# Hybrid decoder layer: the split halves of 24 weight blocks are stored in the middle tiles and loaded in the last one

**Trace summary.** The page is one execution under the profiler, slowest core; times in us unless marked ns, Lnnn a source line. Parts: engine busy times, 40 slices in busy tenths (PEclk is TensorE's granted clock), DMA queues, the critical chain, the costliest instruction groups (busy, mean ns, idle before and its releaser), DMA issues.

```text
span 1366.0 us, 21237 instructions
## 1 busy us (share of the span) xinstructions
PE 1351.6 (99%) x8236; PEld 1338.2 (98%) x8236; DVE 921.5 (67%) x1637; ACT 684.0 (50%) x994; POOL 248.6 (18%) x218
## 2 busy tenths in 40 slices
PE   9999999999999999999999999999999999999997
PEld 8999999999999999999999999999999999999997
DVE  8999655669974455698744467986545689974443
ACT  7556434355664344565643345665434456653332
POOL 3004131110132211101222020112310200140001
PEclk9999999999999999999999999999999999999999
DMA  6543633346526333565353335644433366634327
GB/s 219 152 129 123 217 117 115 115 122 206 148 94 223 123 108 109 147 179 149 113 204 122 108 124 152 174 134 151 167 122 108 125 175 200 177 112 172 122 95 81
DMA packets 140692, 195.92 MB, mean 143 GB/s; under 512 B 83760, under 2 KB 100656, under 8 KB 138928
## 3 DMA queue, kind: packets, MB, share of 16 engines
q1 hardware_dynamic: 140448, 194.54, 46.8%
q10 hardware_dynamic: 144, 0.01, 0.0%
HBM read 174.91 MB, written 19.61 MB: 142 GB/s over the span
## 4 chain that ended last, share of the span: by engine, by line
PE 86%; DVE 10%; DMA 1%; issue 1%; ACT 1%; SPq 0%; DVEq 0%; ACTq 0%
PE Z L551 27%; PE Z L553 27%; PE Z L552 27%; DVE wlo L1095 2%; PE B L604 1%; PE B L682 1%; PE B L672 1%; DVE h_b L1147 1%; DVE kj L1199 0%; DVE xres L1505 0%; DVE snew L1268 0%; DMA vtm<-v_blocks 0%; PE B L581 0%; DMA wraw<-w_all 0%; ACT hhi L1050 0%
## 5 line engine op out<-in xcount | busy, mean ns | idle before, releaser
L1095 DVE TENSOR_TENSOR wlo<-wraw,whi 128x1024 fp32r<-128x1024 f32 x278 | 362.8, 1305 | 306.5 <-ACT whi L823 306.5
L551 PE MATMUL Z<-hhi,whi 128*128 128x416 f32 x1576 | 552.5, 351 | 0.0
L553 PE MATMUL Z<-hhi,wlo 128*128 128x416 f32 x1576 | 549.3, 349 | 0.0
L552 PE MATMUL Z<-hlo,whi 128*128 128x416 f32 x1576 | 549.2, 348 | 0.0
L823 ACT ACTIVATE whi<-wraw 128x1024 fp32r<-128x1024 f32 x278 | 293.3, 1056 | 413.4 <-PE Z L553 412.3
L551 PEld LDWEIGHTS Z<-hhi,whi 128*128 128x128 f32 x1576 | 296.0, 188 | 0.9 <-issue 0.8
L552 PEld LDWEIGHTS Z<-hlo,whi 128*128 128x128 f32 x1576 | 296.0, 188 | 0.5
L553 PEld LDWEIGHTS Z<-hhi,wlo 128*128 128x128 f32 x1576 | 295.9, 188 | 0.3
L553 PE MATMUL Z<-mhi,wlo 128*128 128x416 f32 x320 | 112.3, 351 | 0.0
L552 PE MATMUL Z<-mlo,whi 128*128 128x416 f32 x320 | 111.8, 349 | 0.0
L551 PE MATMUL Z<-mhi,whi 128*128 128x416 f32 x320 | 111.5, 348 | 0.0
(11 more groups left out here) (243 smaller groups left out, 1642.0 us busy)
## 6 DMA issues: line engine op xcount, KB each, us to landing
wraw<-w_all SPq DMA_DIRECT2D x278, 512.0 KB, 3.5
xin<-xT SPq DMA_DIRECT2D x4, 1664.0 KB, 8.3
yT<-xres SPq DMA_DIRECT2D x4, 1664.0 KB, 8.5
xres<-xT SPq DMA_DIRECT2D x4, 1664.0 KB, 7.3
v_blocks<-h_vt SPq DMA_DIRECT2D x80, 52.0 KB, 3.1
vtm<-v_blocks SPq DMA_DIRECT2D x20, 192.0 KB, 3.9
ktm<-k_blocks SPq DMA_DIRECT2D x20, 192.0 KB, 3.5
k_blocks<-kt SPq DMA_DIRECT2D x64, 52.0 KB, 1.9
```

The costliest lines, as they stand in the source:

```text
L551: pe.matmul(out, wh, xh, start=first, stop=False)
L552: pe.matmul(out, wh, xl, start=False, stop=False)
L553: return pe.matmul(out, wl, xh, start=False, stop=final)
L1095: dve.tensor_tensor(wlo[n % RING][:], raw(t, n)[:], whi[n % RING][:].bitcast(F32), ALU.subtract).then_inc(wlo_made, 1)
```

**Old kernel.**

- time, median of 3: 1369.21 us (1368.58 to 1369.66)
- the profiled execution's own time: 1367.73 us
- its span: 1366.0 us
- PE busy: 1351.6 us (99%)
- DVE busy: 921.5 us (67%)
- ACT busy: 684.0 us (50%)
- DMA, mean over the span: 143 GB/s, 195.92 MB
- 278 splits on DVE (`wlo`): 362.8 us, 1305 ns each
- 278 roundings on ACT (`whi`): 293.3 us, 1056 ns each

**Computes.**

```
h = _rmsnorm(x, norm_g)
z = h @ w_in
q, f, i, g_a, u, g_b, m_a, m_b = jnp.split(z, ...)
fgate = lb + (1.0 - lb) * jax.nn.sigmoid(f)
logf = jnp.log(fgate); kin = 1.0 - fgate
qf = jax.nn.silu(q) * (DK ** -0.5)
o, s_new = _hgrn2_chunked(hd(qf), hd(kin), hd(i), hd(logf), s0)
o = _rmsnorm(o, hgrn_norm_g) * jax.nn.silu(hd(g_a))
y_a = o.reshape(B, T, W_A) @ w_proj_a
pooled = _multiscale_pool(u, buf0, pos0)
mixed = jnp.einsum('btgc,gcd->btgd', pooled, w_pool)
y_b = (mixed * pool_scale * jax.nn.silu(g_b)) @ w_proj_b
merged = jax.nn.sigmoid(m_a) * y_a + jax.nn.sigmoid(m_b) * y_b
out = x + merged @ w_out
```

**Change tried.** For 24 units, the first 24 of the list (all of the heads' and the poolings'), both halves are written to a tensor in DRAM in tiles 1 to 3 (every third unit in each, so 8 a tile), right after VectorE has split them. In the last tile those units are neither loaded raw nor split: their two halves are loaded into the ring when TensorE has finished the unit that lay there, four units before. The raw blocks of units 24 to 26 are loaded ahead at the end of tile 3. Two things move from VectorE to ScalarE: `kin`, in every tile, and the second half of the masked values `vms` in the last one, whose clearing is dropped. The semaphores and the waits that only follow the new counts are cut here.

```diff
 ...
 WARM = 3
+SPLIT_KEPT = 24
 FIRST = EARLY + 2
 ...
+        w_split = nc.dram_tensor("w_split", (SPLIT_KEPT, 2, P, D), F32, kind="Internal").ap()
         k_mem = nc.dram_tensor("k_blocks", (T, P), F32, kind="Internal").ap()
 ...
             return t * SUMMED + h + 1 - (POOLED if t < TILES - 1 else 0)
+        def direct(t, n):
+
+            return t == TILES - 1 and n < SPLIT_KEPT
+
+        def stored(t, n):
+
+            return 1 <= t < TILES - 1 and n < SPLIT_KEPT and n % (TILES - 2) == t - 1
+
+        def kept_value(t, n):
+
+            return 32 * sum(1 for u in range(1, t + 1) for i in range(n % RING, NU, RING)
+                            if stored(u, i) and (u < t or i <= n))
+
+        def split_value(t, n):
+
+            return nth(t, NU, n) - (SPLIT_KEPT if t == TILES - 1 else 0)
+
         def raw(t, n):
-            return wraw0[n - RAW] if first(t) and RAW <= n < EARLY else wraw[(t * NU + n) % RAW]
+            return wraw0[n - RAW] if first(t) and RAW <= n < EARLY else wraw[(split_value(t, n) - 1) % RAW]
 ...
                             values_in(t, last, h)
                             keys_in(t, last, h)
+                    if direct(t, s):
+                        split_weights(t, s)
+                    elif stored(t, s):
+                        sp.wait_ge(wlo_made, split_value(t, s))
+                        for part, w in enumerate((whi, wlo)):
+                            sp.dma_start(w_split[s, part], w[s % RING][:].bitcast(F32)).then_inc(w_kept[s % RING], 16)
                     if first(t) and s == 9:
                         weights(t, s - 1)
-                    if (s + RAW < NU or not last) and not (first(t) and (s + RAW < FIRST or s == 8)):
+                    if (s + RAW < NU or not last) and not direct(t, s) and not (first(t) and (s + RAW < FIRST or s == 8)):
                         weights(t, s)
 ...
                 n = s + RAW
-                sp.wait_ge(wlo_made, nth(t, NU, s))
-                r = (t * NU + n) % RAW
+                if t == TILES - 2 and n >= NU:
+                    n += SPLIT_KEPT
+                sp.wait_ge(wlo_made, split_value(t, s))
+                r = (split_value(t, s) - 1) % RAW
                 sp.dma_start(wraw[r][:], w_all[n % NU]).then_inc(w_landed[r], 16)
+
+            def split_weights(t, s):
+
+                if s < RING:
+                    sp.wait_ge(acc_done, acc_ready(t - 1, *ACCS[LAST_ACC[NU - RING + s]]))
+                else:
+                    sp.wait_ge(acc_done, acc_ready(t, *ACCS[LAST_ACC[s - RING]]))
+                sp.wait_ge(w_kept[s % RING], kept_value(t, NU))
+                for part, w in enumerate((whi, wlo)):
+                    sp.dma_start(w[s % RING][:].bitcast(F32), w_split[s, part]).then_inc(w_split_landed[s % RING], 16)
 ...
                         continue
-                    pe.wait_ge(wlo_made, nth(t, NU, s))
+                    if direct(t, s):
+                        pe.wait_ge(w_split_landed[s % RING], 32 * (s // RING + 1))
+                    else:
+                        pe.wait_ge(wlo_made, split_value(t, s))
                     if kind == "y":
 ...
             def split(t, n):
+                if n >= NU:
+                    t, n = t + 1, n - NU
+                if direct(t, n):
+                    return
+                if n >= RING and stored(t, n - RING):
+                    act.wait_ge(w_kept[n % RING], kept_value(t, n - RING))
                 raw_landed(act, t, n)
 ...
                             sigmoid(t, "f", h, sf[h % 2], z_sem("f", h))
+                            if h >= 2:
+                                act.wait_ge(k_made, nth(t, 2 * H, 2 * (h - 2) + 1))
+                            elif t:
+                                act.wait_ge(k_made, nth(t - 1, 2 * H, 2 * (h + 2) + 1))
+                            act.wait_ge(z_sem("f", h), z_done(t, "f", h))
+                            act.activation(kin[h % 2][:], sf[h % 2][:], ACT.Identity, bias=oml[:, h:h + 1],
+                                           scale=noml[:, h:h + 1]).then_inc(kin_made, 1)
                         if s == 4 * h + 2:
 ...
                             high_rows(vs[h // 2], vtm[0:SAMPLE, 3, :], 2).then_inc(split_v, 1)
+                        if s == 4 * h + 8 and last:
+                            act.wait_ge(split_v, 2 * h + 2)
+                            act.wait_ge(smasks, SMASKS)
+                            n = 3 * SAMPLE
+                            for b in range(4):
+                                ins = act.activation(vms[1][0:n, b, :], vs[h // 2][0:n].bitcast(F32), ACT.Copy,
+                                                     scale=bmask[0:n, 4 + b:5 + b])
+                            ins.then_inc(vms_made[1], 1)
                         if s == 4 * h + 9:
 ...
             def split(t, n):
-                dve.wait_ge(whi_made, nth(t, NU, n))
+                if n >= NU:
+                    t, n = t + 1, n - NU
+                if direct(t, n):
+                    return
+                dve.wait_ge(whi_made, split_value(t, n))
                 dve.tensor_tensor(wlo[n % RING][:], raw(t, n)[:], whi[n % RING][:].bitcast(F32),
 ...
                         counts()
-                    if s == 2 and last:
-                        for v in vms:
-                            dve.memset(v[:].bitcast(F32), 0.0)
                     if s in MIX_SLOT:
 ...
                     for h in range(H):
-                        if s == 4 * h + 1:
-                            dve.wait_ge(z_sem("f", h), z_done(t, "f", h))
-                            dve.tensor_scalar(kin[h % 2][:], sf[h % 2][:], noml[:, h:h + 1], oml[:, h:h + 1],
-                                              ALU.mult, ALU.add).then_inc(kin_made, 1)
                         if s == 4 * h + 2:
 ...
                                 n = 3 * SAMPLE
-                                for half in range(2):
-                                    dve.tensor_tensor(
-                                        vms[half][0:n], v[0:n].bitcast(F32).unsqueeze(1).broadcast_to([n, 4, P]),
-                                        bmask[0:n, 4 * half:4 * half + 4].unsqueeze(2).broadcast_to([n, 4, P]),
-                                        ALU.mult).then_inc(vms_made, 1)
+                                dve.tensor_tensor(
+                                    vms[0][0:n], v[0:n].bitcast(F32).unsqueeze(1).broadcast_to([n, 4, P]),
+                                    bmask[0:n, 0:4].unsqueeze(2).broadcast_to([n, 4, P]),
+                                    ALU.mult).then_inc(vms_made[0], 1)
                                 split(t, s + AHEAD)
 ...
```

More of the change, by code:

```diff
@@ L281, in step_kernel @@
         w_landed = [sem(f"w_landed{i}") for i in range(RAW)]
+        w_kept = [sem(f"w_kept{i}") for i in range(RING)]
+        w_split_landed = [sem(f"w_split_landed{i}") for i in range(RING)]
         w0_landed = [sem(f"w0_landed{i}") for i in range(EARLY - RAW)]
@@ L305, in step_kernel @@
         hist_kept, ybm_made, mlo_made = sem("hist_kept"), sem("ybm_made"), sem("mlo_made")
-        h32_made, hlo_made, y_made, vms_made = sem("h32_made"), sem("hlo_made"), sem("y_made"), sem("vms_made")
+        h32_made, hlo_made, y_made, vms_made = sem("h32_made"), sem("hlo_made"), sem("y_made"), [sem(f"vms_made{i}") for i in range(2)]
         lb_made, zeroed, ptmp_made = sem("lb_made"), sem("zeroed"), sem("ptmp_made")
@@ L381, in raw_landed @@
             else:
-                nth_raw = t * NU + n
+                nth_raw = split_value(t, n) - 1
                 beside = sum(1 for early in range(RAW, EARLY) if early % RAW == nth_raw % RAW)
@@ L531, in values_in @@
                 if last:
-                    sp.wait_ge(vms_made, 2 * h)
+                    for made in vms_made:
+                        sp.wait_ge(made, h)
                 sp.dma_start(vtm[:, 0:NG, :], v_mem[0:PT].rearrange("(g p) v -> p g v", p=P)).then_inc(vtm_landed, 16)
@@ L608, in small @@
                         if last:
-                            pe.wait_ge(vms_made, 2 * h + 1)
+                            pe.wait_ge(vms_made[0], h + 1)
                             sample_products(h, B7, vms[0])
@@ L615, in small @@
                         pe.wait_ge(s_made, s_value(t, last, h, NG - 1))
-                        pe.wait_ge(vms_made, 2 * h + 2)
+                        pe.wait_ge(vms_made[1], h + 1)
                         sample_products(h, B6, vms[1])
@@ L734, in tile @@
                         if i == 0:
-                            pe.wait_ge(wlo_made, nth(t, NU, s + 1))
+                            pe.wait_ge(wlo_made, split_value(t, s + 1))
                             for u in range(2):
```

**After the run.** New time over old: 1.0028, so close to no change.

The changed kernel takes 1372.45 us (median of 8 runs, 1371.49 to 1374.8) against 1368.78 us for the kernel before, a ratio of 1.0028 with a 95% interval of [1.0019, 1.0037]. It is slower by 3.7 us, where a gain of 1.8 us had been forecast.

A forecast was written before the change was run, and what follows sets the result against it. TensorE was taken to bound the kernel, 1351.6 us busy out of 1366.0. The sum was 1369.2 - 1.8, about 1367.5 us, 8 in 10 between 1364.5 and 1373.

The forecast's parts named there:

- the stores and the gate cost nothing in the middle tiles: Middle tiles: eight pairs of stores a tile and the gate on ScalarE win nothing and should cost nothing.
- start of the program stays as it is: Start and end of the program: claimed to stay as they are, with no time added or won.
- The last tile's gain: Head part of the last tile: VectorE relieved of 31 us of splits, so TensorE's 1.8 us of idle time goes.
- The fear of traffic: Last tile: values and keys queue behind megabytes or halves come late, some 2 us at four heads, 1376 us; slower 0.20.
- the 14 us that the forecast gave them: Last tile: a load of halves has three units, about 14 us, before TensorE needs it; slack expected to hold.
- its estimate of 308 GB/s at full use: DMA engines, last tile: 222 GB/s took 0.72, so full use about 308 GB/s; 327 would be asked in the busiest stretch.

**Why the prediction was wrong.**

The forecast was a gain of 1.8 us in the last tile and no cost elsewhere; the kernel became slower by 3.7 us (1372.45 against 1368.78). That this time still lies in the stated range, 1364.5 to 1373, is no merit of the mechanism: the costs that made it had been put at nothing.

**The main cause.** The loss has two parts, and neither lies in the last tile. First, in tiles 1 and 3 a pair of stores of split halves stands in the one DMA queue between a head's key stores and its key loads. It makes the last key load go out 2.16 us later (6.09 us after the key stores instead of 3.93), and TensorE, which had 0.5 us of slack there in tile 1 and 0.3 us in tile 3, stalls for 1.3 and 1.9 us; the second stall was followed by a fall of TensorE's clock that matches 1.6 us more. With only four pairs of these stores moved behind the loads, and not a byte less, all middle tiles are back at 267.9 us, and the kernel takes 1369.27 us, 1.0004 of the time before instead of 1.0028. Second, the gate `kin` on ScalarE makes tile 0 longer by 2.7 us. With it back on VectorE tile 0 ends at 275.9 us instead of 278.8, and the kernel takes 1370.67 us, 1.0013. With both edits together it takes 1366.56 us, 0.9986 [0.9977, 0.9995].

**The step "the stores and the gate cost nothing in the middle tiles" failed.** It argued from busy shares: ScalarE 17.66 us of 30, the DMA engines 0.59. A mean share says nothing about the one load whose deadline is 0.3 us away. That TensorE showed no idle time at all in a middle tile says that nothing is to be won there, but not that nothing can be lost; it only means that each wait ended in time, by a margin that the trace shows when the landing of a load is set beside the start of its user. In tile 2, which lost nothing, the pair between keys and loads (unit 16) met more slack: the last key load of the changed kernel lands at 622.9 + 3.8 = 626.7 us there, and TensorE takes it up at 627.9.

**The step "start of the program stays as it is" failed.** The forecast gave `kin` on ScalarE no price in tile 0 and had no row of that tile. There VectorE is busy for 37.91 us in the stretch of 40 us from 60 us on, because it also scales the accumulators, and VectorE and ScalarE wait for each other in turn: VectorE scales, ScalarE takes the sigmoid, then rounds a block, then VectorE splits. In ScalarE's order kin comes before the rounding, with 0.74 us against 0.40 to 0.58 us on VectorE. From VectorE's scaling of the fourth head's f to its first split behind it (`ylo`) it is 2.84 us in the changed kernel (84.77 to 87.61) and 2.02 before (82.82 to 84.84). What VectorE waited for from 20 to 150 us, the kernel before:

```profile
DVE h_kin L1374 <- ACT h_sf L857: 2.0, 3, 0.8
DVE wlo L1095 <- ACT whi L823: 1.2, 3, 0.5
DVE ylo L1457 <- ACT yhi L996: 0.6, 1, 0.6
```

and the changed kernel:

```profile
DVE wlo L1163 <- ACT whi L872: 5.6, 3, 2.4
DVE ylo L1497 <- ACT yhi L1056: 2.2, 1, 2.2
```

VectorE has less to do in tile 0 and waits more: 5.6 us instead of 1.2 for rounded weight blocks, and 7.8 us instead of 3.8 over these lines, though the wait of kin for the sigmoid is gone. With kin back on VectorE the wait for rounded weight blocks is 1.4 us. The attention block of the third head, which VectorE hands to TensorE, is made at 94.9 us instead of 92.2, and TensorE stands idle for 1.6 us before it. In all it waits 3.2 us in tile 0 for attention blocks, keys and squares (2.1 + 0.6 + 0.5), against 0.6 us before: 2.6 of the 2.7 us.

**The last tile's gain was right in size and wrong in its source.** 1.8 us had been forecast, for 31 us of splits taken off VectorE, and the tile became 2.3 us shorter. But with the splits kept and only kin and half of the masked values moved the tile takes 273.3 us, against 275.2 before and 272.9 with everything. On top of the moves the dropped splits are worth 0.4 us. With the splits dropped and kin on VectorE it is 273.2 us. Half of the masked values and their clearing are off VectorE in each of these kernels; these two edits were not made alone, so whether they suffice stays open.

**The fear of traffic was named in the wrong tile.** The strongest way to a slower end was said to be values and keys queueing behind the megabytes of the last tile. There the DMA engines are busy up to 0.93 at 315 GB/s, and TensorE waits for none of it; the halves land in 4.6 and 5.9 us, well within the 14 us that the forecast gave them, and its estimate of 308 GB/s at full use was low. The mechanism was right, but it struck where fewer bytes move on the whole (172 GB/s and 0.53 over a middle tile), since what counts is what stands ahead of a load with no slack. On this the Trainium skill, "DMA: Bandwidth & Descriptors", section "Queues, rings and completion order", says that each DMA engine takes the descriptors of a ring in order. The value load behind the stores (with a raw block between, as before) agrees: 5.0 us to landing instead of 3.7, and 4.1 us where the stores were put behind the loads. The last key load does not show it, 4.9 us in both; its delay lay in the issuing, 1.01 us for the two stores and 1.14 us more for the three issues behind them.

**Size.** The trace adds up: +2.7 + 1.4 + 3.5 - 2.3 is 5.3 us, and the two profiled spans differ by 5.2 us. The medians differ by only 3.7 us: the profiled run of the kernel before (1367.73 us) lies 1.05 us below its median, and that of the changed kernel (1372.97 us) 0.5 us above its own. It holds a dip of the clock, told below; whether the other runs have one, no trace shows (their mean granted clocks differ, from 0.996 to 0.999).

**What to carry to other kernels.**

Before a transfer is put into a queue, see which later one in that queue has the least slack, landing against first use, and put the new one behind it; a free DMA engine does not help a load that is issued late. Work moved to an idler engine still delays what stands behind it in that engine's order, so look at who waits for that engine in every stage, the first tile above all, and not at its busy share. When several changes are made at once, read the time tile by tile: a loss of 7.6 us and a gain of 2.3 us were hidden in a sum of 5.3 in the profiled runs.

**What the runs showed of the hardware.**

A stall of TensorE can cost more than its own length. After the 1.90 us without a matmul in tile 3 the granted clock fell to half, 1.2 GHz of 2.4, and came back by 861 us. The windows of the changed kernel (us, PE, PEld, DVE, ACT, POOL, clock, DMA share, GB/s):

```profile
853.00:855.00 2.00, 0.11 (x1) 0.11 (x2) 0.68 (x2) 1.41 (x2) 0.00 (x0) 1.00 0.97 356
855.00:857.00 2.00, 2.00 (x11) 1.97 (x12) 1.96 (x6) 1.97 (x3) 0.00 (x0) 0.67 0.97 250
857.00:859.00 2.00, 2.00 (x7) 1.90 (x7) 1.93 (x5) 0.10 (x1) 0.00 (x0) 0.50 1.00 367
859.00:861.00 2.00, 2.00 (x12) 2.00 (x11) 1.93 (x8) 1.41 (x3) 0.00 (x0) 0.98 1.02 338
```

Where the clock was 0.50, 7 matmuls were begun in 2 us; where it was 0.98, 12. Tile 3 is longer by 3.5 us: 1.9 of waiting and 1.6 that match the slower clock. With kin back on VectorE the stall at the same place was 1.7 us, the clock stayed at 1.00 from 845 to 865 us, and the tile was longer by 1.8 us only. So nearly equal stalls cost 1.8 or 3.5 us. Nor is it the length of the stall alone: in tile 0 of the kernel that keeps no unit and only moves `kin` and half of the masked values, TensorE stood idle for 1.57 us before an attention block, up to 94.97 us, and the clock fell as well,

```profile
95.00:100.00 5.00, 5.00 (x24) 4.84 (x25) 4.83 (x15) 3.32 (x7) 0.00 (x0) 0.68 0.69 184
```

while in the changed kernel it stayed at 1.00 from 95 to 100 us, behind 1.64 us before the same block. What decides it stays open. The spread of the run times does not tell either: the changed kernel's reach from 1371.49 to 1374.8 us, the kernel before's from 1367.54 to 1370.08.

The same gate on 128 x 416 elements took 736 ns on ScalarE and 496 ns (398 to 582) on VectorE: the move made the instruction longer by half.
